# Second layer: 24 of 56 weight chunks loaded and cast beside the first fronts, in a ring of their own

**Trace summary.** The page is one execution under the profiler, slowest core; times in us unless marked ns, Lnnn a source line. Parts: engine busy times, 40 slices in busy tenths (PEclk is TensorE's granted clock), DMA queues, the critical chain, the costliest instruction groups (busy, mean ns, idle before and its releaser), DMA issues. The chain is left out here.

```text
span 2705.1 us, 50405 instructions; the slowest of 8 cores (2689.3 to 2705.1 us)
## 1 busy us (share of the span) xinstructions
PE 2271.8 (84%) x13558; PEld 1036.5 (38%) x13558; DVE 1557.5 (58%) x2627; ACT 1553.8 (57%) x3176; POOL 1113.0 (41%) x1141
## 2 busy tenths in 40 slices
PE   2778589999999999999994048999999999999974
PEld 1333234344444444444441013444444444444433
DVE  1556356666444444444442226877778777778753
ACT  3665354555566666666662336766666666666631
POOL 0658122232122122221210026776767776777640
PEclk9999899999999999999997568999999999999985
DMA  4555224343100001000003932434333343333421
GB/s 121 200 178 185 92 95 136 127 140 122 40 32 32 32 32 47 32 32 32 32 32 126 289 94 54 83 85 90 77 77 83 81 97 75 77 83 83 87 67 61
DMA packets 260995, 239.48 MB, mean 89 GB/s; under 512 B 202081, under 2 KB 206817, under 8 KB 260658
## 3 DMA queue, kind: packets, MB, share of 16 engines
q1 hardware_dynamic: 260722, 236.26, 31.3%
HBM read 135.67 MB, written 57.15 MB: 71 GB/s over the span
## 5 line engine op out<-in xcount | busy, mean ns | idle before, releaser
L708 PE MATMUL bank<-Wa_in,uT 128*128 128x512 bf16 x2720 | 638.7, 381 | 0.1
L1097 POOL TENSOR_SCALAR Sbf<-S,ebl 128x512 bf16<-128x512 f32 x128 | 200.6, 1567 | 830.2 <-DVE S L1008 783.5
L1397 PE MATMUL bank<-Wb_in,uTb 128*128 128x512 bf16 x2112 | 508.5, 385 | 8.2 <-DVE kn L1546 4.7
L708 PEld LDWEIGHTS bank<-Wa_in,uT 128*128 128x128 bf16 x2720 | 253.7, 98 | 295.0 <-issue 18.2
L1397 PEld LDWEIGHTS bank<-Wb_in,uTb 128*128 128x128 bf16 x2112 | 193.6, 99 | 250.6 <-issue 52.2
L1520 ACT ACTIVATE PT<-bank 128x1024 bf16<-128x1024 f32 x256 | 260.9, 1019 | 33.4 <-PE bank L1426 33.2
L1579 DVE TENSOR_TENSOR PT<-PT,LU 128x1024 bf16<-128x1024 bf16 x256 | 245.7, 960 | 48.6 <-ACT PT L1520 45.2
L1447 PE MATMUL bank<-Wb_out,ogTb 128*128 128x512 bf16 x1024 | 245.9, 384 | 11.6 <-DMA ogTb<-ogb 9.8
L810 PE MATMUL bank<-Wa_out,ogT 128*128 128x512 bf16 x1056 | 251.8, 382 | 1.9 <-DVE ogT L1026 1.0
L1645 POOL TENSOR_TENSOR qm<-qm,qm 128x512 f32<-128x512 f32 x132 | 215.9, 1635 | 24.9 <-DVE qm L1563 24.9
L1657 POOL TENSOR_TENSOR ogb<-onrm,sgate 128x512 bf16<-128x512 f32 x128 | 157.7, 1232 | 104.6 <-DVE onrm L1593 104.1
(11 more groups left out here) (243 smaller groups left out, 3966.0 us busy)
## 6 DMA issues: line engine op xcount, KB each, us to landing
xb<-h1s SPq DMA_DIRECT2D x35, 512.0 KB, 3.6
xt<-x_main SPq DMA_DIRECT2D x33, 512.0 KB, 3.6
h1s<-xt SPq DMA_DIRECT2D x33, 512.0 KB, 2.6
wst<-a_w_in SPq DMA_DIRECT2D x32, 512.0 KB, 6.1
Ss<-state_s SPq DMA_DIRECT2D x64, 256.0 KB, 2.9
st_s<-Ss SPq DMA_DIRECT2D x64, 256.0 KB, 3.0
xb<-b_w_in SPq DMA_DIRECT2D x32, 512.0 KB, 6.3
y_main<-xb SPq DMA_DIRECT2D x32, 512.0 KB, 2.6
```

The costliest lines, as they stand in the source:

```text
L708: last = pe.matmul(bk[bank][:, :], lhsT=uT[m_ % 2][:, k, :], rhs=Wa_in[:, k, c0:c0 + 512], start=k == 0, stop=k == 7)
L1097: pool.tensor_scalar(out=Sbf[h][:, :], in0=S[h][:, :], scalar1=ebl[m_ % 3][:, h:h + 1], scalar2=None, op0=ALU.mult).then_inc(a["Sbf"].sem, 1)
L1397: last = pe.matmul(bk[bank][:, :], lhsT=uTb[fj(j) % 2][:, k, :], rhs=W[:, k, c0:c0 + 512], start=k == 0, stop=k == 7)
```

**Starting point.**

| | before |
|---|---|
| median of 3 runs (lowest, highest) | 2705.88 us (2704.61, 2708.93) |
| the profiled execution's own time | 2706.82 us |
| its span (slowest core) | 2705.1 us |
| spans of the 8 cores | 2689.3 to 2705.1 us |
| PE busy | 2271.8 us (84%) |
| DVE, ACT, POOL busy | 1557.5, 1553.8, 1113.0 us |
| ACT busy, 1580:1600 and 1600:1620 us | 4.27 and 10.18 us of 20 |
| DVE busy, same stretches | 6.81 and 6.11 us of 20 |
| POOL busy, same stretches | 9.60 and 8.48 us of 20 |
| DMA share, 1540:1560 and 1580:1600 us | 0.94 and 0.10 |
| granted PE clock, 1540:1560, 1580:1600, 1680:1700 us | 0.50, 0.77, 1.00 |

**Reference program.**

```python
k, v = rope(rmsnorm(u @ w_k)), u @ w_v            # u = rmsnorm(h), once, shared
q, gate = split(rmsnorm(h) @ w_in)                # 1024 -> 2048 + 2048
q = rope(rmsnorm_per_head(q))
o = sliding_window_attention(q, k, v, sinks)      # 128 previous positions + self, 32 heads over 4 kv heads
h = h + (o * silu(gate)) @ w_out                  # 2048 -> 1024
```

**Patch.** 32 chunks stay in the weight stage: `wkv`, and columns 0 to 3071 of `b_w_in`, now column group by column group. The last 24 (columns 3072 to 4095 of `b_w_in`, 8 chunks, and the 16 of `b_w_out`) become steps of the list: `wl` is a load into a ring of four buffers `lw`, `wc` the cast. The casts go to GpSimd (i % 4 = 0), ScalarE (i % 4 = 2) and VectorE (odd i). The first four loads stand right behind the first three loads of rows, the others are spread over the fronts, two of each five steps. The buffers `lw` lie over `PT` and over `ogTb`, which slot 0 is the first to write, so waits on the casts are added ahead of the readers of these weights and the first writers of these buffers.

```diff
--- before.py
+++ after.py
@@ -1154,11 +1154,13 @@
     Vn = m.tile("Vn", [4, 65], BF16)
     sgate = [m.tile(f"sgate{i}", [2048], BF16) for i in range(2)]
     sigb = [m.tile(f"sigb{i}", [512], F32) for i in range(2)]
+    at_PT = m.off
     PT = [m.tile(f"PT{i}", [2, 2, 4, 128], BF16) for i in range(2)]
     den = m.tile("den", [8, 4], F32)
     rec = m.tile("rec", [8, 4], F32)
     onrm = [m.tile(f"onrm{i}", [4, 2, 64], F32) for i in range(2)]
     ogb = m.tile("ogb", [2048], BF16)
+    at_ogT = m.off
     ogTb = [m.tile(f"ogTb{i}", [16, 128], BF16) for i in range(2)]
     print("second layer ends at", m.off)
     m = Plan(nc, m0.off)
@@ -1172,6 +1174,10 @@
     m = Plan(nc, at_xb + 4096)
     OTf = m.tile("OTf", [4, 8, NT], F32)
     Pz = m.tile("Pz", [2, 4, NSEQ, 4 * TS], BF16)
+    m = Plan(nc, at_PT)
+    lw = [m.tile(f"lw{i}", [1024], F32) for i in (0, 1)]
+    m = Plan(nc, at_ogT)
+    lw += [m.tile(f"lw{i}", [1024], F32) for i in (2, 3)]
     m = Plan(nc, at_qm)
     Ps = m.tile("Ps", [2, 4, 4 * NT], BF16)
 
@@ -1212,13 +1218,26 @@
         out = []
         for k in range(8):
             out.append((wkv[k * 128:(k + 1) * 128, :], Wkv[:, k, :], 512, gkv[:, k:k + 1]))
-        for k in range(8):
-            for c0 in range(0, 4096, 1024):
+        for c0 in range(0, 3072, 1024):
+            for k in range(8):
                 out.append((b_w_in[k * 128:(k + 1) * 128, c0:c0 + 1024], Wb_in[:, k, c0:c0 + 1024], 1024,
                             gb[:, k:k + 1]))
-        for k in range(16):
-            out.append((b_w_out[k * 128:(k + 1) * 128, :], Wb_out[:, k, :], 1024, None))
         return out
+
+    def late_chunk(i):
+
+        if i < 8:
+            return b_w_in[i * 128:(i + 1) * 128, 3072:4096], Wb_in[:, i, 3072:4096], gb[:, i:i + 1]
+        return b_w_out[(i - 8) * 128:(i - 7) * 128, :], Wb_out[:, i - 8, :], 1.0
+
+    lw_pool, lw_act, lw_dve = Signal(nc, "lw_pool"), Signal(nc, "lw_act"), Signal(nc, "lw_dve", 2)
+    lw_in = [Signal(nc, f"lw_in{i}", unit=16) for i in range(4)]
+
+    def lw_cast(i):
+
+        if i % 4 == 0:
+            return lw_pool(i // 4)
+        return lw_act(i // 4) if i % 4 == 2 else lw_dve(i // 4, i % 4 // 2)
 
     JS = NMAIN + 100
     LAST = NMAIN - 1
@@ -1231,7 +1250,7 @@
 
         return 0 if j == JS else j
 
-    order_b = [("load", JS), ("load", 0), ("load", 1), ("rms", JS), ("xT", JS), ("tab", JS), ("rms", 0), ("xT", 0), ("kv", JS),
+    fronts = [("load", JS), ("load", 0), ("load", 1), ("rms", JS), ("xT", JS), ("tab", JS), ("rms", 0), ("xT", 0), ("kv", JS),
                ("q", JS, 0), ("kn", JS), ("q", JS, 1), ("qn", JS, 0), ("q", JS, 2), ("qn", JS, 1), ("kT", JS), ("tab", 0),
                ("kv", 0), ("q", JS, 3), ("qn", JS, 2), ("kn", 0), ("g", JS, 0), ("qn", JS, 3), ("QT", JS, 0), ("QT", JS, 1),
                ("ga", JS, 0), ("gs", JS, 0), ("g", JS, 1), ("kT", 0), ("rms", 1), ("ga", JS, 1), ("gs", JS, 1), ("g", JS, 2),
@@ -1240,6 +1259,15 @@
                ("qn", 1, 1), ("kT", 1), ("QT", 1, 0), ("q", 1, 3), ("xT", 2), ("qn", 1, 2), ("g", 1, 0), ("qn", 1, 3),
                ("ga", 1, 0), ("gs", 1, 0), ("g", 1, 1), ("ga", 1, 1), ("gs", 1, 1), ("g", 1, 2), ("ga", 1, 2),
                ("gs", 1, 2)]
+    order_b = fronts[:3] + [("wl", i) for i in range(4)] + fronts[3:8]
+    for u, st in enumerate(fronts[8:]):
+        order_b.append(st)
+        if u % 5 in (0, 2) and 2 * (u // 5) + u % 5 // 2 < 24:
+            i = 2 * (u // 5) + u % 5 // 2
+            order_b.append(("wc", i))
+            if 1 <= i <= 20:
+                order_b.append(("wl", i + 3))
+    order_b += [x for i in range(24) if ("wc", i) not in order_b for x in (("wl", i), ("wc", i)) if x not in order_b]
     for n in range(NB + 1):
         j, jj, o = n + 2, n + 1, n - 1
         order_b += [("sc", n, 0), ("QT", jj, 1), ("g", jj, 3), ("sc", n, 1), ("oT", o, 1), ("mk", n, 0), ("ga", jj, 3),
@@ -1255,7 +1283,7 @@
     def exists(st):
         if st[0] in ("sc", "mk", "pv", "oT", "y", "hb", "store"):
             return 0 <= st[1] < NB
-        return st[1] == JS or st[1] <= NB
+        return st[0] in ("wl", "wc") or st[1] == JS or st[1] <= NB
 
     order_b = [st for st in order_b if exists(st)]
     j_uses = [st for st in order_b if st[0] in ("kv", "q", "g")]
@@ -1336,7 +1364,10 @@
         def _(sp):
             for st in order_b:
                 op, j = st[0], st[1]
-                if op == "load":
+                if op == "wl":
+                    sp.wait_ge(*lw_cast(j - 4))
+                    sp.dma_start(out=lw[j % 4][:, :], in_=late_chunk(j)[0]).then_inc(lw_in[j % 4].sem, 16)
+                elif op == "load":
                     f = fj(j)
                     if f >= 6:
                         sp.wait_ge(*b_y[f % 4]((f - 6) // 4))
@@ -1361,6 +1392,9 @@
                     n, half = j, st[2]
                     sp.wait_ge(*s["og"](n, 1 + 2 * half))
                     sp.wait_ge(*s["yp"](n - 2, 1))
+                    if n < 2:
+                        sp.wait_ge(*lw_cast(22))
+                        sp.wait_ge(*lw_cast(23))
                     sp.dma_start_transpose(out=ogTb[n % 2][:, 8 * half:8 * half + 8, :],
                                            in_=ogb[:, 1024 * half:1024 * half + 1024]).then_inc(b_ogT[half].sem, 16)
                 if op == "kT":
@@ -1407,6 +1441,9 @@
                 elif op in ("q", "g"):
                     g = st[2]
                     pe.wait_ge(*jfree(st))
+                    if op == "g" and j == JS and g == 2:
+                        for i in (4, 6, 7):
+                            pe.wait_ge(*lw_cast(i))
                     project(j, Wb_in, g * 512 + (2048 if op == "g" else 0),
                             jbank(st)).then_inc(s["gp" if op == "g" else "qp"].sem, 1)
                 elif op == "sc":
@@ -1443,6 +1480,9 @@
                             pe.wait_ge(*s["hb"](n - 1, 1))
                     if half == 0:
                         pe.wait_ge(*b_ogT[part](n))
+                        if n == 0 and part == 0:
+                            for i in (20, 22, 23):
+                                pe.wait_ge(*lw_cast(i))
                     for k in range(8 * part, 8 * part + 8):
                         last = pe.matmul(bk[C_Y][:, :], lhsT=ogTb[n % 2][:, k, :], rhs=Wb_out[:, k, half * 512:(half + 1) * 512],
                                          start=k == 0, stop=k == 15)
@@ -1453,7 +1493,11 @@
         def _(act):
             for st in order_b:
                 op, j = st[0], st[1]
-                if op == "rms":
+                if op == "wc" and j % 4 == 2:
+                    _, dst, g = late_chunk(j)
+                    act.wait_ge(*lw_in[j % 4](j // 4))
+                    act.activation(out=dst, in_=lw[j % 4][:, :], func=AF.Copy, scale=g).then_inc(lw_act.sem, 1)
+                elif op == "rms":
                     f = fj(j)
                     act.wait_ge(*b_x[f % 4](f // 4))
                     act.wait_ge(*s["rr"](f - 1))
@@ -1515,6 +1559,9 @@
                 elif op == "sc":
                     n, t = j, st[2]
                     g, kt_i = t // 2, t % 2
+                    if n == 0 and t == 0:
+                        act.wait_ge(*lw_cast(20))
+                        act.wait_ge(*lw_cast(21))
                     act.wait_ge(*s["pv"](n, g - 2))
                     act.wait_ge(*s["sc"](n, 2 * t + 1))
                     act.activation(out=PT[g % 2][:, :, kt_i, :, :], in_=SC2[:, :].rearrange("p (h j t) -> p h j t", h=2, j=4),
@@ -1524,7 +1571,12 @@
         def _(dve):
             for st in order_b:
                 op, j = st[0], st[1]
-                if op == "rms":
+                if op == "wc" and j % 2:
+                    _, dst, g = late_chunk(j)
+                    dve.wait_ge(*lw_in[j % 4](j // 4))
+                    dve.tensor_scalar(out=dst, in0=lw[j % 4][:, :], scalar1=g, scalar2=None,
+                                      op0=ALU.mult).then_inc(lw_dve.sem, 1)
+                elif op == "rms":
                     f = fj(j)
                     dve.wait_ge(*s["rr"](f))
                     dve.wait_ge(*b_uT(f - 1))
@@ -1609,7 +1661,12 @@
 
             for st in order_b:
                 op, j = st[0], st[1]
-                if op == "tab":
+                if op == "wc" and j % 4 == 0:
+                    _, dst, g = late_chunk(j)
+                    pool.wait_ge(*lw_in[j % 4](j // 4))
+                    pool.tensor_scalar(out=dst, in0=lw[j % 4][:, :], scalar1=g, scalar2=None,
+                                       op0=ALU.mult).then_inc(lw_pool.sem, 1)
+                elif op == "tab":
                     pool.wait_ge(*s["kmm"](fj(j) - 1))
                     tables(CK, SK, GK, GKn, j).then_inc(s["tk"].sem, 1)
                     if j:
```

**Effect.** The kernel now needs 0.71% less time.

The change makes the kernel faster: ratio to before 0.9929, 95% interval 0.9909 to 0.9948. It took 2685.00, 2685.97 and 2690.23 us, before 2704.61 to 2708.93 us.

The account below looks back on a forecast made before the run. The prediction took the kernel, where the change acts, to be bound by DMA and then by latency, not by TensorE. Its sum was 2706 - 43 + 22 = 2685 us, with a range of 2668 to 2701 us.

Parts of the forecast that it names:

- the shorter stage: Weight stage, in series with everything: without 24 chunks at 1.79 us each it ends 43 us earlier.
- What is given back beside the fronts: From first load of rows to first score matmul: delayed transposes and GpSimd casts add some 22 us, to about 97.
- The rival that the ring stops the whole list for 54 us: Beside the fronts: six rounds stop SyncE's list 9 us each, giving 2717 us; chance 0.06 for slower by over 0.2%.
- The five equal steps: Fronts' chain: about five transposes held up by or landing behind loads, 3 to 4 us each, 15 to 20 us.
- The other 5 us of the forecast: Fronts: six GpSimd casts take 16 us on a half busy engine; a third, 5 us, may show.
- The blocks after them stay as they are.: Blocks after the fronts: no change in their time, so no term in the sum.

**Why the prediction was right, and which step of it missed.**

The prediction was 2685 us, 2668 to 2701, faster with 0.87. The measured 2685 to 2690 us lie inside, and the sum was off by little: -21 forecast, about -19 measured. That it came so close is in part luck: its terms missed in both directions, the shorter stage by +2.4 us, what is given back by -4.0 us and the blocks behind by +3.6 us. (The times of stages here are medians over the 8 cores of one profiled execution.)

- **Main cause: the weight stage of the second layer is shorter because 24 of its chunks are gone.** The prediction said 24 x 1.79 = 43 us, as the stage goes at the pace of its transfers and lies in series with the rest. Measured: 100.4 to 59.8 us, -40.6. With the late chunks neither loaded nor cast the fronts went back to 73.2 us (74.2 before) and slot 0, the first slot of attention up to the first output projection, to 33.1 us (33.4 before). That kernel took 2681.0 us; less the 14.2 us that a memset added for it cost in the weight stage it is an estimated 2667 us, 39 us below before. So this term is worth nearly its whole size at the end of the kernel.
- **What is given back beside the fronts: forecast 22 us, measured 18.0.** The prediction put all of it into the fronts, 74.6 to about 97 us. They took 87.0 us, 12.9 more than before; the other 5.2 us are in slot 0. The rival that the ring stops the whole list for 54 us did not come.
- **Its split into causes.** The prediction gave most of it to transposes held up by, or landing behind, ring loads: 3 to 4 us at each of five. The direction was right: with all 24 loads and only the last four casts the two stages were 16.1 us longer than before, and in the change the transposes into `uTb` landed after 5.0 us instead of 3.1. The five equal steps were not there. The trace shows one delay of 3.5 us at the start, gone when the first four loads were issued behind the first two transposes, and some 9 us between the projections of the halo block and of block 1 (30.9 us apart, 22.0 before), where nine ring loads stand in SyncE's list ahead of the transpose and the DMA engines are full (shares of 0.95 and 1.05 in two stretches of 10 us). The other 5 us of the forecast were for the casts on GpSimd. With all 24 casts on their three engines and only the first four loads, the two stages were 8.0 us longer, of which 2.9 us stood at the first projection behind these loads; 5.1 us are left for the casts of all three engines, and no run shows GpSimd's share. The parts do not add (16.1 + 5.1 is more than 18.0); that casts are partly hidden behind waits for loads would explain it, but was not tested.
- **The step that failed: "The blocks after them stay as they are."** Slot 0, the first of the blocks, grew by 5.2 us. The trace shows where: ScalarE stands 3.1 us at cast 22, whose load was one of the last three issued, before it writes the first probabilities, and TensorE waits 5.24 us for them instead of 1.09. The ring buffers lie over `PT`, so ScalarE had to wait for casts 20 and 21 too; these ended 1.5 us before it could start, so here the place of cast 22 in the list was the last to let go. No run took the two apart. And the blocks from the first store on took 928.5 us instead of 924.9. That +3.6 us is not explained. On four of the eight cores the last of them took 17.2 to 17.3 us, on the others 14.6 to 14.8, as on six cores before (14.6 to 14.9); that is 0.7 us of the mean. The rest is spread, no block longer by over 1.4 us and some shorter. It isn't clearly a consequence of the late loads: the kernel without any late step had 927.5 us, the one with all loads and four casts 923.5 us.

A first reading of the changed trace alone would also be wrong in one thing. It shows TensorE idle for 7.16 us because VectorE stands at a cast, with the load issued behind 32 small stores. With these stores moved behind two of the loads the idle went to 1.35 us, and the next one, for block 1's transpose, from 7.59 to 16.40 us; the time stayed, at 2687.6 us. With 16 loads moved behind that transpose the delay moved behind it too: 2686 to 2688 us. Four orders of the same 24 loads gave fronts plus slot 0 of 124.0 to 127.7 us. What they share is 24 x 512 KB through the one issuing list, with four buffers that let the next load in only when one is cast. How much of the 16 us is the order of issue and how much the full DMA engines was not taken apart by a run: none moved the loads to another issuing engine or used more buffers. At one step the traces show both. With all loads and four casts, block 1's transpose was issued 7.6 us after the matmuls that it had to wait for, before 3.9 us, and its reader started 9.6 us after the issue, before 3.4 us.

The Trainium skill, "DMA: Bandwidth & Descriptors", section "Queues, rings and completion order", says that all that SyncE issues shares one ring on each DMA engine, whose descriptors are consumed in ring order. The traces agree: transposes that landed after 3.1 us with four late loads left took 5.0 us with 24, and the first projection started at 11.6 instead of 15.0 us when four loads were issued behind the first two transposes instead of ahead. That the DMA engines' bandwidth is shared would slow a transpose too, and these numbers don't tell the two apart.

**What to carry to other kernels.**

A load stage in series is worth nearly its whole time when it is moved beside work that leaves the DMA engines idle; price what it gives back by the transfers more than by the casts: here 43 us of transfers, with four casts left, gave back 16 us, and 24 casts 5 us. Before the order of such loads is tuned, ask whether a wait goes away or only moves; compare the sum of the stages up to the first point that all orders share. The last casts of such a ring stand in front of the first work behind it, by their place in the list and by the buffers that it takes over; a slow cast on one engine (2.8 us on GpSimd) also holds back the loads behind it.

**What the runs showed of the hardware.**

A memset of 128 x 16384 bf16 on GpSimd took 13.75 us, and a VectorE cast of 128 x 512 float32 to bf16 that overlapped it (it started 1.0 us before the memset and ended 0.3 us after it) took 15.06 us instead of 0.49 us. The whole weight stage grew by 14 us, as the ring's next load waited for that cast. The Trainium skill, "Trainium Architecture — The Big Picture", section "What this means for kernel authors", says of the port pair that VectorE and GpSimd share that "it's an exclusive lock (not a bandwidth split)"; the cast that lost all of the memset's time agrees with that.

The issuing engine's list can leave the DMA engines idle: in ten microseconds in which SyncE issued nothing but small stores of 4 KB, 0.33 us for most of them, the DMA engines were 4% busy, and the loads behind the stores were not issued.
